# Delta rule: the first inversion levels on the 32x32 diagonal blocks alone, in four row groups of TensorE

## The chip, the cores and the metric

The kernel runs on one core of a Trainium2 chip as one launch. The metric is the device time of the launch in microseconds; its median over three runs of the kernel before is 1773.02 us (1772.75 to 1775.62). The profiled execution, from which every duration below comes, took 1780.3 us.

## The reference, cut to what matters

One step of a hybrid decoder: a projection, softmax attention with forget gates in eight heads, a gated delta rule in four heads of 128 dimensions, an output projection and a feed-forward block, over a prompt of 1024 tokens and 8 single decode tokens. The change touches the delta rule of the prompt. It is computed in chunks in WY form, and each chunk asks for a unit lower triangular system to be solved:

```
kk = jnp.einsum('bhnid,bhnjd->bhnij', kc, kc)
a_mat = jnp.where(strict, bc[..., :, None] * kk * decay, 0.0)
lhs = a_mat + jnp.eye(c, dtype=f32)
rhs = jnp.concatenate([vc * bc[..., None], kc * (bc * jnp.exp(gcum))[..., None]], axis=-1)
sol = lax.linalg.triangular_solve(lhs, rhs, left_side=True, lower=True, unit_diagonal=True)
```

The kernel takes chunks of 128 tokens, so there are 8 chunks for each of 4 heads, and it forms the inverse of each 128x128 matrix I + A instead of solving.

## The kernel before, in words

The program runs in stages: input norms; projection with attention and the page cache interleaved; the delta rule (`gdn`); output projection; feed-forward; final norm. Every instruction's order is written out by hand for each engine, and engines wait for one another by counting semaphores (`need`). PE executes its queue in order.

`gdn` takes the heads in two pairs (0,1 and 2,3). For a pair it forms A transposed (`aT`) and the decayed query-key products (`keys_keys`, `keys_queries`), inverts I + A for 8 chunks of both heads, multiplies the inverse with the keys (`per_chunk` into `wT`), and then walks the 8 chunks in order (`chain`), which carries the state. In the chain of pair 0 the inputs of pair 1 are prepared beside it (`next_inputs`).

The inverse is built by doubling. Level 0 is I minus the entries directly beside the diagonal (`first_inverse`, and its transpose by `turn_first`). At level l the blocks of size 2^l on the diagonal are already inverted, and two products give the off-diagonal block: z = masked A times the inverse, then the inverse times z. Levels 1 to 4 run on whole 128x128 matrices (`invert_levels`, L1826, L1835): GpSimd masks A for each level (`level_mask`, L2091), PE makes z for the 8 chunks, ScalarE copies it out of PSUM (`copy_banks`, L1965), PE makes the second product, VectorE subtracts it (`update`, L2185), PE transposes the new inverse (L1841), and VectorE copies the transpose out (`turned_out`, L2191). The two heads of the pair alternate, and each head is handled in halves of four chunks, so that PE works on one while ScalarE and VectorE work on the other. Levels 5 and 6 (`products_32`, L1784, L1794, L1795; `products_64`, L1806, L1813) use blocks of 32 and 64 alone, in parts of the array. An fp32 matmul appears in the trace as two MATMUL records, each with a LDWEIGHTS record; a transpose appears as one of each.

Before the levels of a pair PE waits for the first inverse and its transpose, for the decayed queries (`q_ready`), and for pair 1 also for the output norms of pair 0 (`orstd_ready`) and its decode states (`sdec_ready`).

## Time and profile before

| what | value |
|---|---|
| median of three runs | 1773.02 us |
| profiled execution, its own time | 1780.3 us |
| its span from first to last instruction | 1778.7 us |
| mean granted TensorE clock | 0.945 |
| PE busy | 1639.4 us, 92% of the span |
| VectorE, ScalarE, GpSimd busy | 54%, 38%, 29% |
| records on PE and on the weight loads | 11055 and 11055 |

The delta rule stands at 657 to 905 us of the span. Instruction code reaches the engines by DMA queues of the kind "instruction"; the page lists 65 packets and 1.06 MB on queue 8 and 48 packets on queue 14. A share of a DMA queue is the time of its packets over the time of all 16 DMA engines, so share x 16 x window, divided by the packets, is the time of one packet.

### The profile page before, as it was taken

To read this page: it belongs to the slowest core of one execution; us is meant where nothing else is said; L and a number is where in the kernel's file an instruction comes from. 1 tells how busy PE (TensorE), PEld (TensorE's weight loads), DVE (VectorE), ACT (ScalarE), POOL (GpSimd) and SP (SyncE) were. 2 spreads that over 40 slices of the span, in tenths; PEclk is the share of its full clock that TensorE was granted. 3 is DMA by queue.
4 is the path that set the end of the run, shared out by engine and by line. 5 is a ranking of instruction groups with operands and counts; after the bars stand their busy time and mean duration, and the time that the engine had idled before them with its cause. 6 is when DMAs were issued, how large, how long until landed. Compare 5 with 4: busy or idle time off the path is not lost. (4 is left out here: it accounts for less than half of the span.)

```text
span 1778.7 us, 30680 instructions
## 1 busy us (share of the span) xinstructions
PE 1639.4 (92%) x11055; PEld 1545.8 (87%) x11055; DVE 958.1 (54%) x1711; ACT 681.3 (38%) x1083; POOL 507.8 (29%) x293
## 2 busy tenths in 40 slices
PE   6998898998998658988979999999999999999998
PEld 6987797797787448868869999999999999999997
DVE  4637648649649755474365454444444445445344
ACT  5424634533633632243353422222222223344344
POOL 5123333233223115132012122222222224445441
PEclk9899998999999868889789999999999999999999
DMA  5334344343453382003043211111111111311122
GB/s 157 103 107 122 111 139 118 110 150 108 120 150 101 98 291 104 2 27 108 4 169 96 84 48 47 47 47 47 47 47 47 47 41 43 119 48 50 41 66 96
DMA packets 213893, 156.06 MB, mean 88 GB/s; under 512 B 23617, under 2 KB 202721, under 8 KB 212848
## 3 DMA queue, kind: packets, MB, share of 16 engines
q1 hardware_dynamic: 168204, 117.85, 21.8%
q10 hardware_dynamic: 45064, 36.68, 6.5%
q8 instruction: 65, 1.06, 0.3%
q14 instruction: 48, 0.39, 0.1%
q0 software_dynamic: 512, 0.07, 0.1%
HBM read 122.90 MB, written 31.83 MB: 87 GB/s over the span
## 5 line engine op out<-in xcount | busy, mean ns | idle before, releaser
L208 PE MATMUL ps<-x_hi,w_hi 128*128 128x344 f32 x1584 | 508.3, 321 | 1.1 <-issue 1.1
L209 PE MATMUL ps<-x_lo,w_hi 128*128 128x344 f32 x1584 | 505.7, 319 | 0.0
L210 PE MATMUL ps<-x_hi,w_lo 128*128 128x344 f32 x1584 | 505.6, 319 | 0.0
L208 PEld LDWEIGHTS ps<-x_hi,w_hi 128*128 128x128 f32 x1584 | 297.6, 188 | 3.0 <-issue 1.4
L210 PEld LDWEIGHTS ps<-x_hi,w_lo 128*128 128x128 f32 x1584 | 298.0, 188 | 0.0
L209 PEld LDWEIGHTS ps<-x_lo,w_hi 128*128 128x128 f32 x1584 | 297.3, 188 | 0.1
L208 PE MATMUL ps<-h_hi,wm_hi 128*128 128x344 f32 x672 | 227.2, 338 | 3.0 <-ACT sqr L1186 1.4
L209 PE MATMUL ps<-h_lo,wm_hi 128*128 128x344 f32 x672 | 218.3, 325 | 0.0
L210 PE MATMUL ps<-h_hi,wm_lo 128*128 128x344 f32 x672 | 218.1, 325 | 0.0
L2502 POOL TENSOR_TENSOR w_lo<-w_raw,w_hi 128x1024 fp32r<-128x1024 f32 x42 | 110.0, 2619 | 371.2 <-ACT w_hi L2670 371.2
L208 PEld LDWEIGHTS ps<-h_hi,wm_hi 128*128 128x128 f32 x672 | 130.0, 193 | 27.7 <-issue 20.0
L2849 DVE TENSOR_TENSOR x_lo<-ffn_act,x_hi 128x2064 fp32r<-128x2064 f32 x36 | 87.1, 2421 | 122.8 <-ACT x_hi L2725 122.8
L2506 POOL TENSOR_TENSOR w_lo<-w_raw,w_hi 128x512 fp32r<-128x512 f32 x44 | 112.0, 2554 | 134.7 <-ACT w_hi L2712 134.7
L2670 ACT ACTIVATE w_hi<-w_raw 128x1024 fp32r<-128x1024 f32 x44 | 46.7, 1060 | 261.9 <-PE ps L210 261.9
L764 POOL TENSOR_TENSOR wm_lo<-wm_raw,wm_hi 128x1024 fp32r<-128x1024 f32 x28 | 70.3, 2512 | 258.5 <-ACT wm_hi L760 258.5
L2811 DVE TENSOR_TENSOR gate_ext<-ps,sums 128x344 f32<-128x344 f32 (+1 forms) x66 | 33.7, 514 | 187.9 <-PE ps L210 187.9
L209 PEld LDWEIGHTS ps<-h_lo,wm_hi 128*128 128x128 f32 x672 | 129.8, 193 | 0.6 <-issue 0.2
L210 PEld LDWEIGHTS ps<-h_hi,wm_lo 128*128 128x128 f32 x672 | 129.5, 193 | 0.0
L2725 ACT ACTIVATE x_hi<-ffn_act 128x2064 fp32r<-128x2064 f32 x36 | 69.4, 1930 | 117.6 <-PE ps L210 117.6
L2822 DVE SCALAR_TENSOR_TENSOR sums<-gate_ext,fconv_f,sums 128x1048 f32<-128x1048 f32 x44 | 99.6, 2264 | 3.3
L1367 POOL TENSOR_TENSOR v_past<-v_past,fox_small 128x1024 f32<-128x1024 f32 x30 | 64.0, 2134 | 101.0 <-DMA v_past<-in_cache_v 101.0
L208 PE MATMUL ps<-mix_hi,w_hi 128*128 128x344 f32 x192 | 62.2, 324 | 10.0 <-DVE mix_lo L2779 10.0
(429 smaller groups left out, 2741.1 us busy)
## 6 DMA issues: line engine op xcount, KB each, us to landing
w_raw<-in_w_up SPq DMA_DIRECT2D x44, 512.0 KB, 3.9
k_past<-in_cache_k SPq DMA_DIRECT2D x256, 64.0 KB, 1.9
v_past<-in_cache_v SPq DMA_DIRECT2D x256, 64.0 KB, 2.0
wm_raw<-in_w_in ACTq DMA_DIRECT2D x28, 512.0 KB, 4.3
w_raw<-in_w_down SPq DMA_DIRECT2D x44, 256.0 KB, 2.7
gdn_scratch<-conv ACTq DMA_DIRECT2D x12, 528.0 KB, 3.4
xT<-x_scratch SPq DMA_DIRECT2D x1, 4128.0 KB, 12.2
x_scratch<-xT SPq DMA_DIRECT2D x8, 516.0 KB
```

Source lines behind the costliest of these rows:

```text
L208: pe.matmul(out, w_hi, a_hi, start=first, stop=False)
L209: pe.matmul(out, w_hi, a_lo, start=False, stop=False)
L210: return pe.matmul(out, w_lo, a_hi, start=False, stop=last)
L764: pool.tensor_tensor(self.w_lo[:, n % 2], self.w_raw[:], self.w_hi[:, n % 2].bitcast(F32), ALU.subtract).then_inc(self.w_split_lo, 1)
L1367: pool.tensor_tensor(vb, vb, probs.unsqueeze(2).broadcast_to([P, 2 * PAGES, FD]), ALU.mult).then_inc(v_weighed.sem, 1)
L2502: pool.tensor_tensor(w_lo[:, i], w_raw[:, i], w_hi[:, i].bitcast(F32), ALU.subtract).then_inc(wu_lo, 1)
L2506: pool.tensor_tensor(unit_slot(w_lo, n), unit_slot(w_raw, n), unit_slot(w_hi, n).bitcast(F32), ALU.subtract).then_inc(wd_lo, 1)
L2670: act.activation(w_hi[:, i], w_raw[:, i], ACT.Copy).then_inc(wu_hi, 1)
L2725: act.activation(v.hi[:, slot:slot + 2], act_t[:, 2 * u:2 * u + 2], ACT.Copy).then_inc(rot_hi, 1)
L2811: ins = dve.tensor_tensor(gate[:, FTAPS - 1 + a:FTAPS - 1 + a + n], ps[:, g, 0:n], rstd[:, a:a + n], ALU.mult)
L2822: ins = dve.scalar_tensor_tensor(out=y, in0=gate[:, i:i + FCONV], scalar=par[:, i:i + 1], in1=y, op0=ALU.mult, op1=ALU.add)
L2849: dve.tensor_tensor(v.lo[:, slot:slot + 2], act_t[:, 2 * u:2 * u + 2], v.hi[:, slot:slot + 2].bitcast(F32), ALU.subtract).then_inc(rot_lo, 1)
```

## The change

Levels 0 to 4 touch only the 32x32 blocks on the diagonal of each matrix. The changed kernel stores these blocks alone: a head's tile is 128 partitions (four blocks below each other) by 8 chunks x 32 columns, 256 columns where there were 1024. ScalarE copies the blocks of A out (`take_quads`), GpSimd masks these (`level_mask` now in three instructions per head), and PE works on blocks of 32x32, one in each of four row groups of the array (`products_16`). Both the inverse and its transpose are updated by products at each level, so the transposes and their copies are gone; PSUM is copied out in one instruction per head and level. Level 5 starts from the compact form. The blocks are then placed into the full inverse, which GpSimd has filled with zeros (`place_quads`, `place_corner`, `upper_quads`). The masks for the compact form are made once at the start of the program, and masks for levels 5 and 6, which were not used, are no longer made.

The diff, cut to its core:

```diff
+QUAD = 32
+QUADS = P // QUAD
...
+            def quads(ap):
+                return ap.rearrange("p l (b i) -> p l b i", i=QUAD)
+
+            masks, idents = quads(v.level_mask[:]), quads(v.ident[:].unsqueeze(1))
+            pool.tensor_tensor(v.quad_mask[:], masks[:, :, 0], masks[:, :, 1], ALU.add)
+            pool.tensor_tensor(v.quad_ident[:].unsqueeze(1), idents[:, :, 0], idents[:, :, 1], ALU.add)
+            for b in range(2, QUADS):
+                pool.drain()
+                pool.tensor_tensor(v.quad_mask[:], v.quad_mask[:], masks[:, :, b], ALU.add)
+                pool.tensor_tensor(v.quad_ident[:].unsqueeze(1), v.quad_ident[:].unsqueeze(1), idents[:, :, b], ALU.add)
...
-        z_mat = [[blocks(a) for a in part(6)], [blocks(a) for a in part(1)]]
-        inv = [blocks(a) for a in part(7)]
+        corner = [part(6), part(1)]
+        compact = [a.rearrange("p (n c i) -> p n c i", n=4, i=QUAD) for a in part(7)]
+        inv_q, invT_q, z_q, a_q = ([a[:, n] for a in compact] for n in range(4))
...
-            return blocks(gc_row[PAIR * pair + s][:]) if l % 2 else blocks(decayT[pair][s])
+            src, n = (gc_row[PAIR * pair + s], 0) if l == MASKED_LEVELS else (decayT[pair][s], l)
+            return src[:, n * NBLK * QUAD:(n + 1) * NBLK * QUAD].rearrange("p (c i) -> p c i", i=QUAD)
+
+        def z_corner(pair, s):
+            return corner[pair][s][64:128, 0:512].rearrange("p (c i) -> p c i", i=64)
+
+        def inv_corner(pair, s):
+            return corner[pair][s][0:64, 512:1024].rearrange("p (c i) -> p c i", i=64)
...
-                need(pe, y0_ready[s], pair, 1)
-                turn(bank, invT[h]).then_inc(y0_turned[s].sem, 1)
+                need(pe, level_ready[s], pair, 1)
+                for c in range(NBLK):
+                    for b in range(QUADS):
+                        mm = pe.matmul(ps[quad(b), bank, c * QUAD:(c + 1) * QUAD], level(pair, s, 0)[quad(b), c], v.quad_ident[quad(b)], start=True, stop=True)
+                mm.then_inc(y0_turned[s].sem, 1)
+
+            def products_16(pair, l):
+                for s, h in heads(pair):
+                    need(pe, level_ready[s], pair, 2 if l < MASKED_LEVELS else 3)
+                    if l > 1:
+                        need(pe, xy_out[s], pair, l - 1)
+                    for c in range(NBLK):
+                        for b in range(QUADS):
+                            mm = pe.matmul(ps[quad(b), 4 * s, c * QUAD:(c + 1) * QUAD], level(pair, s, l)[quad(b), c], inv_q[s][quad(b), c],
+                                           start=True, stop=True)
+                    mm.then_inc(z_done[s].sem, 1)
+                for s, h in heads(pair):
+                    need(pe, z_out[s], pair, l)
+                    for c in range(NBLK):
+                        at = c * QUAD // 2
+                        for b in range(QUADS):
+                            pe.matmul(ps[quad(b), 4 * s + 2, at:at + QUAD // 2], invT_q[s][quad(b), c], halves(z_q[s][quad(b), c], l)[:, :, 0],
+                                      start=True, stop=True)
+                        for b in range(QUADS):
+                            mm = pe.matmul(ps[quad(b), 4 * s + 2, 128 + at:128 + at + QUAD // 2], z_q[s][quad(b), c],
+                                           halves(invT_q[s][quad(b), c], l)[:, :, 1], start=True, stop=True)
+                    mm.then_inc(xy_done[s].sem, 1)
...
                 for l in range(1, MASKED_LEVELS + 1):
-                    for s, h in heads(pair):
-                        for hf in range(2):
-                            n = 2 * (l - 1) + hf
-                            need(pe, level_ready[s], pair, l + 1)
-                            if l > 1:
-                                need(pe, t_out[s], pair, n - 1)
-                            for c in range(4 * hf, 4 * hf + 4):
-                                mm = pe.matmul(ps[:, 4 * s + hf, (c % 4) * P:(c % 4 + 1) * P], level(pair, s, l)[:, c], inv[s][:, c], start=True, stop=True)
-                            mm.then_inc(z_done[s].sem, 1)
-                    for s, h in heads(pair):
-                        for hf in range(2):
-                            n = 2 * (l - 1) + hf
-                            need(pe, z_out[s], pair, n + 1)
-                            zm = z_mat[pair][s]
-                            for c in range(4 * hf, 4 * hf + 4):
-                                at = (c % 4) * P // 2
-                                mm = pe.matmul(ps[:, 4 * s + 2 + hf, at:at + P // 2], zm[:, c], halves(invT[h][:, c], l)[:, :, 1], start=True, stop=True)
-                            mm.then_inc(xy_done[s].sem, 1)
-                    for s, h in heads(pair):
-                        for hf in range(2):
-                            need(pe, xy_out[s], pair, 2 * (l - 1) + hf + 1)
-                            for c in range(4 * hf, 4 * hf + 4):
-                                mm = pe.transpose(ps[:, 4 * s + hf, (c % 4) * P:(c % 4 + 1) * P], invT[h][:, c], v.ident[:])
-                            mm.then_inc(t_done[s].sem, 1)
+                    products_16(pair, l)
...
+            def take_quads(pair, s):
+                need(act, a_ready[s], pair, 1)
+                for b in range(QUADS):
+                    ins = act.activation(a_q[s][quad(b)], blocks(aT[pair][s])[quad(b), :, quad(b)], ACT.Copy)
+                ins.then_inc(a_quads[s].sem, 1)
...
+            def product_out(pair, s, l):
+                need(act, z_done[s], pair, l)
+                need(act, xy_done[s], pair, l - 1)
+                act.activation(z_q[s], ps[:, 4 * s, 0:256].rearrange("p (c i) -> p c i", c=NBLK), ACT.Copy).then_inc(z_out[s].sem, 1)
...
-            def level_mask(pair, s, l):
-                pool.tensor_tensor(level(pair, s, l), blocks(aT[pair][s]), v.level_mask[:, l].unsqueeze(1).broadcast_to([P, NBLK, P]),
-                                   ALU.mult).then_inc(level_ready[s].sem, 1)
+            def level_mask(pair, s, first, end):
+                if end <= MASKED_LEVELS:
+                    out = decayT[pair][s][:, first * 256:end * 256].rearrange("p (l c i) -> p l c i", c=NBLK, i=QUAD)
+                else:
+                    out = level(pair, s, first).unsqueeze(1)
+                n = end - first
+                pool.tensor_tensor(out, a_q[s].unsqueeze(1).broadcast_to([P, n, NBLK, QUAD]),
+                                   v.quad_mask[:, first:end].unsqueeze(2).broadcast_to([P, n, NBLK, QUAD]), ALU.mult).then_inc(level_ready[s].sem, 1)
...
+                    pool.memset(beta_row[h], 0.0).then_inc(inverse_zeroed[s].sem, 1)
+                for s, h in heads(pair):
+                    need(pool, a_quads[s], pair, 1)
                     need(pool, qk_out[s], pair, 1)
-                    level_mask(pair, s, 0)
-                for l in range(1, MASKED_LEVELS + 1):
-                    for s, h in heads(pair):
-                        if l == 1:
-                            need(pool, q_ready[s], pair, 1)
-                        if l == 2:
-                            need(pool, y0_ready[s], pair, 1)
-                        if l >= 3:
-                            need(pool, z_done[s], pair, 2 * (l - 2))
-                        level_mask(pair, s, l)
+                    level_mask(pair, s, 0, 1)
+                for s, h in heads(pair):
+                    level_mask(pair, s, 1, MASKED_LEVELS)
+                for s, h in heads(pair):
+                    need(pool, q_ready[s], pair, 1)
+                    level_mask(pair, s, MASKED_LEVELS, MASKED_LEVELS + 1)
...
+            def first_out(pair, s, bank):
+                need(dve, y0_turned[s], pair, 1)
+                dve.tensor_tensor(inv_q[s], v.quad_ident[:].unsqueeze(1).broadcast_to([P, NBLK, QUAD]),
+                                  ps[:, bank, 0:256].rearrange("p (c i) -> p c i", c=NBLK), ALU.subtract).then_inc(x0_ready[s].sem, 1)
+
+            def update(pair, s, l):
+                need(dve, xy_done[s], pair, l)
+                x = halves(inv_q[s].rearrange("p c i -> p (c i)"), l)[:, :, 0]
+                dve.tensor_tensor(x, x, ps[:, 4 * s + 2, 0:128].rearrange("p (n w) -> p n w", w=1 << l), ALU.subtract)
+                y = halves(invT_q[s].rearrange("p c i -> p (c i)"), l)[:, :, 1]
+                dve.tensor_tensor(y, y, ps[:, 4 * s + 2, 128:256].rearrange("p (n w) -> p n w", w=1 << l), ALU.subtract).then_inc(xy_out[s].sem, 1)
+
+            def upper_quads(pair, s, h):
+                dve.memset(inv_corner(pair, s)[quad(0), :, quad(1)], 0.0)
+                need(dve, inverse_zeroed[s], pair, 1)
+                for b in range(2, QUADS):
+                    dve.tensor_copy(invT[h][quad(b), :, quad(b)], invT_q[s][quad(b)])
...
+                if c in (6, 7):
+                    take_quads(1, c - 6)
...
```

The order on PE at the inversion of pair 0, before: L1755 is `turn_first`, then level 1 to 4 as products (L1826, L1835) and transposes (L1841), then the level with blocks of 32.

```order
L1755 MATMUL ps<-ident,g_ahead 128x128 x16
L1826 MATMUL ps<-g_work,g_ahead 128x128 x16
L1835 MATMUL ps<-g_ahead,g_work 128x64 x16
L1841 MATMUL ps<-ident,g_ahead 128x128 x16
...
L1784 MATMUL ps<-g_work 32x32 x32
L1794 MATMUL ps<-g_work,g_ahead 32x32
L1795 MATMUL ps<-g_ahead,g_work 32x32
```

The same place after: L1806 is `turn_first`, L1816 makes z for both heads of the pair, L1824 and L1827 are the two update products, which alternate in fours for 16 chunks (8 of each of two heads) before the next level's L1816; L1837, L1845 and L1849 are the level with pairs of 32.

```order
L1806 MATMUL ps<-quad_ident,g_work 32x32 x64
L1816 MATMUL ps<-g_work 32x32 x64
L1824 MATMUL ps<-g_work 32x16 x4
L1827 MATMUL ps<-g_work 32x16 x4
...
L1837 MATMUL ps<-g_work 32x32 x32
L1845 MATMUL ps<-g_work 32x32 x16
L1849 MATMUL ps<-g_work 32x32 x8
```

A level of a pair was 16 + 16 matmuls and 16 transposes of 128 rows; it is now 64 + 128 matmuls of 32 rows.

On VectorE at the same place, before: L2177 is `first_inverse`, L2173 `decay_queries`, L2185 `update` and L2191 `turned_out`.

```order
L2158 TENSOR_TENSOR g_work<-ps,g_work 128x512 x8
L2177 TENSOR_TENSOR g_ahead<-ident,g_work 128x1024 x2
L2173 TENSOR_TENSOR g_ahead<-g_ahead 128x1024 x2
L2185 TENSOR_TENSOR g_ahead<-g_ahead,ps 128x128x2 x4
L2191 COPY g_work<-ps 128x128x2 x4
```

After: L2218 is `first_inverse`, L2222 `first_out` (ScalarE's before), L2214 `decay_queries`, L2228 and L2230 the two halves of `update`.

```order
L2199 TENSOR_TENSOR g_work<-ps,g_work 128x512 x8
L2218 TENSOR_TENSOR g_work<-quad_ident,g_work 128x256 x2
L2222 TENSOR_TENSOR g_work<-quad_ident,ps 128x256 x2
L2214 TENSOR_TENSOR g_ahead<-g_ahead 128x1024 x2
L2228 TENSOR_TENSOR g_work<-g_work,ps 128x64x2
L2230 TENSOR_TENSOR g_work<-g_work,ps 128x64x2
```

The work ahead of the decayed queries is a quarter as wide, and one step has come from ScalarE.

## Rows read from the trace of the kernel before

**Rows 1.** Page, parts 1 and 2: busy time, granted clock.

```profile
PE 1639.4 (92%) x11055; PEld 1545.8 (87%) x11055; DVE 958.1 (54%) x1711; ACT 681.3 (38%) x1083; POOL 507.8 (29%) x293
PEclk9899998999999868889789999999999999999999
```

**Rows 2.** Windows; stretch: us, busy us (records) of each engine, clock, DMA, GB/s.

```profile
686.19:724.40 38.21, 38.21 (x320) 38.08 (x320) 16.67 (x49) 10.03 (x22) 16.12 (x7) 0.93 0.00 1
724.40:736.27 11.87, 10.00 (x258) 9.29 (x258) 5.48 (x16) 3.02 (x8) 1.33 (x1) 0.71 0.02 3
805.11:843.60 38.49, 38.49 (x320) 38.33 (x320) 15.66 (x34) 9.55 (x16) 9.42 (x4) 0.92 0.36 125
843.60:855.20 11.60, 9.67 (x260) 9.07 (x260) 5.79 (x16) 3.01 (x8) 0.00 (x0) 0.73 0.01 3
```

**Rows 3.** Timeline, PE, pair 0: start, us, instruction, idle before and releaser.

```profile
680.49 3.68 PE L1755 MATMUL ps<-ident,g_ahead 128*128 128x128 f32 x16 [5.49 <-DVE g_ahead L2177]
686.19 6.50 PE L1826 MATMUL ps<-g_work,g_ahead 128*128 128x128 f32 x32 [2.02 <-POOL g_ahead L2091]
...
724.44 1.28 PE L1784 MATMUL ps<-g_work 32*32 32x32 f32 x64
...
728.99 0.21 PE L1794 MATMUL ps<-g_work,g_ahead 32*32 32x32 f32 x1 [1.55 <-issue]
```

**Rows 4.** Windows around the idle stretch of PE inside level 5, pair 0.

```profile
725.90:727.30 1.40, 1.26 (x116) 1.16 (x116) 0.54 (x2) 0.79 (x3) 0.00 (x0) 1.00 0.09 18
727.30:729.00 1.70, 0.15 (x18) 0.04 (x4) 1.13 (x3) 0.00 (x0) 0.00 (x0) 1.00 0.00 0
729.00:730.00 1.00, 1.00 (x20) 0.96 (x21) 0.66 (x2) 0.00 (x0) 0.00 (x0) 0.69 0.00 0
```

**Rows 5.** DMA queues, 724 to 732 us: GB/s in 40 slices, instruction queue.

```profile
GB/s 0 0 0 0 0 0 0 0 0 0 123 0 0 0 0 0 0 0 0 0 0 0 0 0 0 0 0 0 0 0 82 0 0 0 0 0 0 0 0 0
q8 instruction: 2, 0.03, 2.3%
```

**Rows 6.** Instruction queue: 686 to 725, 838 to 856, 100 to 600 us.

```profile
q8 instruction: 2, 0.03, 0.3%
q8 instruction: 3, 0.05, 1.3%
q8 instruction: 24, 0.39, 0.3%
```

**Rows 7.** Windows: 100 to 600 us, and the tail of pair 1.

```profile
100.00:600.00 500.00, 458.07 (x3024) 397.53 (x3022) 329.11 (x701) 233.34 (x447) 152.86 (x89) 0.96 0.42 122
845.55:850.90 5.35, 3.69 (x135) 3.33 (x125) 3.34 (x8) 1.40 (x4) 0.00 (x0) 0.81 0.02 3
```

**Rows 8.** Timeline, VectorE and GpSimd, ahead of pair 0's levels.

```profile
675.04 1.29 DVE L2158 TENSOR_TENSOR g_work<-ps,g_work 128x512 f32<-128x512 f32 x2 [0.50 <-PE ps L1750]
677.08 4.49 DVE L2177 TENSOR_TENSOR g_ahead<-ident,g_work 128x1024 f32<-128x1024 f32 x2 [0.75 <-POOL g_work L2091]
681.49 2.35 DVE L2173 TENSOR_TENSOR g_ahead<-g_ahead 128x1024 f32<-128x1024 f32 x2
674.70 4.65 POOL L2091 TENSOR_TENSOR g_work<-g_work,level_mask 128x1024 f32<-128x1024 f32 x2 [10.78 <-DVE g_work L2158]
```

**Rows 9.** Timeline, PE and VectorE, ahead of pair 1's levels.

```profile
786.60 7.19 PE L1906 MATMUL ps<-g_work,g_nat 8*128 8x512 f32 x8 [1.81 <-DVE g_work L2245]
793.72 1.97 PE L1755 MATMUL ps<-ident,g_beta 128*128 128x128 f32 x8
795.48 4.72 PE L1911 MATMUL ps<-g_work,ones 128*128 128x344 f32 x12
805.11 6.76 PE L1826 MATMUL ps<-g_work,g_gc 128*128 128x128 f32 x32 [4.92 <-ACT g_work L2007]
783.65 2.89 DVE L2245 TENSOR_TENSOR g_work<-g_nat,ident 8x1024 f32<-8x1024 f32 x1
```

**Rows 10.** Page part 5 and timelines: evictions and updates.

```profile
L1965 ACT ACTIVATE g_work<-ps 128x512 f32<-128x512 f32 x40 | 23.2, 596 | 72.1 <-PE ps L1826 43.5 <-PE ps L1755 28.6
725.16 1.58 ACT L2025 ACTIVATE g_work<-ps 32x256 f32<-32x256 f32 x4 [5.29 <-PE ps L1784]
711.26 0.42 DVE L2185 TENSOR_TENSOR g_ahead<-g_ahead,ps 128x256 f32<-128x256 f32 x1 [2.62 <-PE ps L1835]
```

More of the change, by code:

```diff
@@ L350, in _ @@
             pool.drain()
-            for l in range(7):
+            for l in range(MASKED_LEVELS + 1):
                 b = 1 << l
@@ L2045, in _ @@
                 for s, h in heads(pair):
-                    for p in range(2):
-                        product_out_32(pair, s, p)
+                    place_corner(pair, s)
+                for s, h in heads(pair):
+                    place_quads(pair, s, h)
                 for s, h in heads(pair):
@@ L2287, in _ @@
                 for s, h in heads(pair):
-                    for p in range(2):
-                        update_32(pair, s, h, p)
+                    dve.drain()
+                    upper_quads(pair, s, h)
+                for s, h in heads(pair):
+                    update_32(pair, s, h)
                 for s, h in heads(pair):
```

146 lines of the change are left out of this document (68 added, 78 removed).

## The prediction

> **What bounds the kernel now.** I read the page's busy shares first: PE is busy 92% of the span, at a mean granted clock of 0.945 [rows 1]. The change touches only the inversion in the delta rule, so the second view is the table of windows around it. Levels 1 to 4 take 38.21 us in pair 0 and 38.49 us in pair 1, and PE is busy in all of it, while VectorE, ScalarE and GpSimd are busy for less than half [rows 2]. So PE bounds the levels, and nothing else does; the 320 records a pair run back to back. The tail (levels 5 and 6) takes 11.87 and 11.60 us, with PE busy for 10.00 and 9.67.
>
> The third view is PE's timeline. In level 5 of pair 0 it stops in the middle of a row of matmuls that wait for no semaphore: 1.55 us, released by "issue" [rows 3]. In the 1.40 us before the stop PE had 116 matmul and 116 load records, 232 instructions; in the 1.70 us of the stop only 4 loads began [rows 4]. The DMA view explains it. Two instruction packets run there, one from the slice at 726.0 us and one from the slice at 730.0 us, 1.47 us each (2.3% x 16 x 8 / 2) [rows 5]. The first ends at 727.5 and PE goes on at 729.0; the second begins 1.0 us after PE goes on. Over 500 straight us 24 packets served 3024 + 3022 records, 252 instructions a packet [rows 6, 7]. I read this so: PE works on one block of about 256 instructions while the next is fetched; the fetch is begun about 1 us after a block is entered, takes a packet's time, and the block is usable about 1.5 us later. One block per 4.0 us is then the most that PE can be fed: 64 instructions a us. Nowhere else does this kernel reach that. In the levels PE used 640 instructions in 38 us. The same code in pair 1 shows no such stop: 135 + 125 records took 5.35 us [rows 7], a block per 5.35 us, so the fetch was in time.
>
> **What the change removes and adds on PE.** A level of one head pair was 32 matmuls (two records each) and 16 transposes, 80 records or 160 instructions with their loads. Now it is 64 + 128 = 192 matmuls of 32 rows, 384 records or 768 instructions: exactly three blocks. In array time this is cheap. In level 5, 116 records on four tiles took 1.40 us with one gap in it, and with two tiles 64 records took 1.28 us; so 17 to 24 ns a matmul on four tiles, 3.3 to 4.6 us a level in place of 9.5. Fed at one block per period, a level takes three periods.
>
> The period: 4.0 us as measured with a packet of 1.47 us. The other packets near here are shorter: 0.94 us (0.3% x 16 x 39 / 2) and 1.25 us (1.3% x 16 x 18 / 3) [rows 6]. The mean of the seven is 1.22 us, which gives 4.0 - 1.47 + 1.22 = 3.8 us. The ends are 3.5 us (all packets of 0.94) and 4.1 us. I take 3.8.
>
> Levels 1 to 4 are 3072 instructions, 12 blocks. A block's boundary lies anywhere in the first one, so there are about 11 full periods and some 1.6 us at both ends: 11 x 3.8 + 1.6 = 43.4 us. Before it was 38.21 and 38.49: **5.2 and 4.9 us lost, 10.1 in all.** The handovers between engines lie inside the stops: an eviction of 256 columns by ScalarE is near the 0.40 us of L2025 (596 ns for 512 columns), an update near the 0.42 us of L2185, two of these [rows 10], so about 2 us from z to the next level, in a period where PE is done with its block after 1.1 us, or some 2.2 at the lower clock.
>
> The tail has 448 instructions, 1.75 blocks, where it had 512. Level 6 is unchanged and bound by PE (about 7 of the 11.6 to 11.9 us). Ahead of it level 5 gains the stop of 1.55 us and some shorter evictions, and must wait for one block's arrival, 0 to 3.8 us. I take the tail at no change, between -2 and +2 us a pair.
>
> **What becomes shorter ahead of the levels.** In pair 0 the level-0 masks of GpSimd take 4.65 us for two, VectorE's first inverse 4.49 us for two, its decayed queries 2.35 us, and PE starts at 686.19 [rows 3, 8]. Now both are a quarter as wide: some 0.6 us each, and the first inverse, its transposed twin and the queries come to about 5 us after VectorE's last eviction, which ends at 676.33 (675.04 + 1.29). `turn_first` on PE needs no first inverse. GpSimd's mask for levels 1 to 3 is 768 wide, 1.7 to 2 us a head at 4.65 / 2 for 1024, beside it, and can slow VectorE (2.24 us for what later takes 1.2). So PE starts at 681.5 to 683.3, taken 682.4: **3.8 us gained**. ScalarE's copies of the A blocks, four of about 0.4 us a head [rows 10], run in its idle time.
>
> In pair 1 PE's row ahead of the levels is outer products from 786.60, the second `turn_first` (1.76 us from its start to the next row's), the squares, and the wait for ScalarE until 805.11 [rows 9]. The second `turn_first` moves ahead of the outer products, where PE stands idle for VectorE. VectorE's L2245 ran at 2.89 us beside GpSimd's masks and will again. I take **2.5 us gained**, between 1 and 4. In the chain of pair 0 ScalarE's new copies fall into gaps of nearly 2 us; if a gap is too short it costs at most 1.4 us twice. The masks made once at the start, eight small GpSimd instructions, are hidden behind PE there; if not, about 3 us.
>
> Sum against the profiled 1780.3 us: +10.1 - 3.8 - 2.5 + 0 = +3.8, so 1784.1; on the median of 1773.0 this is **1776.8 us**. The spread of the profiled run over the median (7.3 us) is kept out of it.
>
> **Rivals.** *A, the code is fetched far enough ahead.* The stop at 727.3 was then a single event of another kind. A level would be bound by its handovers and PE's 3.3 to 4.6 us, at the lower clock up to 6.5: 14 to 26 us for four instead of 38. With 3 us at the start and 1.5 at the tail that is 17 to 29 us a pair, 34 to 58 in all; 1727 us, on the other side of my forecast. For it: pair 1 passed the same code without a stop, and 232 instructions came in 1.4 us. Against it: the packets' times fit the stop at both ends, and the stop came after 38 us of slow use, when a deep buffer would have been full. The Trainium skill (Runtime: NRT & Kernel Launch, Instruction fetch mechanics) says that PE's instruction buffer holds 2,048 instructions and that the fetch of the next 256 is mostly hidden; by that, A would be right. The stop in the trace speaks against it.
>
> *B, the fetch is quicker than its one measured case.* With 3.5 us a period, 22 periods give back 6.6 us: 1770 us. For it: two packets at 0.94 us. Decided by whether packets stay under 1 us when PE drains its blocks.
>
> *C, the period is 4.1 us or more and the handovers don't fit into it.* At 4.1 the levels cost 6.6 us more; one late handover of 0.5 us a level adds 4: 1787 us. For it: the only period seen in full was 4.0.
>
> *D, the four tiles don't run side by side.* Then a matmul costs over 60 ns (two tiles at 32 to 40 ns each), a level 12 us, about a period's worth: +7 us at the full clock, 1784, and far more at the lower one. Level 5 on four tiles speaks against it.
>
> **How the numbers follow.** The forecast (feeding bounds, 3.6 to 4.0 us a period) has 0.50, with its own range of 1771 to 1784; A 0.15, B 0.14, C 0.17, D 0.04. The range of 1764 to 1790 leaves out A and the ends of C and D. 0.2% (3.5 us) is about what a measurement can tell from no change. Faster: A, two thirds of B, a tenth of the forecast, 0.29. Within: a third of B, 0.22 of the forecast, 0.27. Slower: the rest, 0.44.
>
> **What would show it.** Right: packets on the instruction queue 3.5 to 4.1 us apart through the levels; PE rows with stops of 2 to 3 us released by "issue", in the middle of rows of matmuls; PE busy for under half of the levels; each level 11 to 12 us; level 1 of pair 0 starting near 682.4. The granted clock would be at its lower level (1.2 GHz) for most of it, as it fell after the stop here (1.00 before, 0.69 in the microsecond after) [rows 4], and would not matter. Wrong: a level under 8 us (A), or stops released by ScalarE or VectorE rather than by issue; starts of the levels where they were would take away the 6.3 us gained.

## The result, and the profile after

The changed kernel took 1793.38 us (median; 1790.94 to 1796.72) against 1773.17 us before, a ratio of 1.0112 (1.0090 to 1.0134). Timed again beside other runs it was 1793.74 against 1778.45 us, 1.008 (1.0065 to 1.0096). It is slower; I had said 1776.8 us, 1764 to 1790. The profiled execution's span is 1789.4 us (its own time 1790.94) where it was 1778.7, so this pair of traces holds 10.7 us of the difference. At PE's landmarks (first record of each step) the delta rule and all behind it grew by 11.8 us; it began 1.1 us earlier.

The page after: the busy row of all engines and the granted clock in 40 slices (to [rows 1]).

```profile
PE 1610.8 (90%) x13647; PEld 1514.6 (85%) x13647; DVE 936.0 (52%) x1691; ACT 676.1 (38%) x1087; POOL 472.7 (26%) x289
...
PEclk9899998999999865685789999999999999999999
```

Windows of levels 1 to 4 and of the tail, pair 0 and then pair 1 (to [rows 2]; columns as there).

```profile
684.32:724.88 40.56, 22.64 (x1525) 21.39 (x1527) 7.08 (x32) 3.89 (x14) 1.01 (x2) 0.50 0.02 5
724.88:738.86 13.98, 11.70 (x252) 11.24 (x243) 6.18 (x19) 5.49 (x14) 1.10 (x1) 0.50 0.01 3
809.30:854.75 45.45, 22.98 (x1531) 21.72 (x1536) 4.46 (x15) 3.07 (x8) 0.00 (x0) 0.50 0.32 108
854.75:867.47 12.72, 11.63 (x248) 11.28 (x240) 5.93 (x17) 5.49 (x14) 0.00 (x0) 0.50 0.02 5
```

PE was busy for all of the levels before; now for 22.6 of 40.6 us, and no engine is busy for more. From landmark to landmark the levels grew by 2.3 and 6.95 us, the tails by 2.4 and 1.9 (the windows of [rows 2] take in 0.2 and 0.8 us of the step behind the tail, so their 11.87 and 11.60 us are 11.6 and 10.8 by landmarks). PE's timeline in level 1 of pair 0 shows what fills the rest (to [rows 3]).

```profile
684.32 1.95 PE L1816 MATMUL ps<-g_work 32*32 32x32 f32 x125 [5.11 <-DVE g_ahead L2214]
...
686.18 0.22 PE L1824 MATMUL ps<-g_work 32*32 32x16 f32 x3
688.24 0.25 PE L1827 MATMUL ps<-g_work 32*32 32x16 f32 x4 [1.83 <-issue]
```

It ran the 128 records of L1816 and the first ones of the second products in 2.1 us, then stopped 1.83 us in the middle of a row that waits for nothing. The groups of this window, by line (busy, mean of one, idle before and what ended it), show the same over all four levels:

```profile
L1824 PE MATMUL ps<-g_work 32*32 32x16 f32 x511 | 15.4, 209 | 6.5 <-issue 6.5
L1827 PE MATMUL ps<-g_work 32*32 32x16 f32 x504 | 14.5, 210 | 6.6 <-issue 6.6
...
L1816 PE MATMUL ps<-g_work 32*32 32x32 f32 x384 | 6.4, 237 | 8.5 <-DVE g_ahead L2214 5.1 <-issue 3.4
...
L2058 ACT ACTIVATE g_work<-ps 128x256 f32<-128x256 f32 x8 | 3.1, 384 | 33.1 <-PE ps L1816 33.1
```

All of PE's idle time inside the levels is "issue", 17.9 us (16.5 in the groups shown, 1.4 in L1816 of level 4); ScalarE waits for PE, never PE for it. The DMA view from 684 to 740 us (GB/s in 40 slices of 1.4 us, then the instruction queue) answers to [rows 5, 6]:

```profile
GB/s 0 12 0 12 0 6 12 0 0 12 0 12 0 0 12 0 12 0 12 0 0 12 0 12 0 0 12 0 12 0 0 12 6 0 12 0 0 0 0 0
...
q8 instruction: 14, 0.23, 1.8%
```

Fourteen packets begin between 685.5 and 732.4 us, one each 3.6 us on the average (13 gaps in 46.8 us). That is the feeding that the prediction rests on. In pair 1 the same view (806 to 856 us) has 12 such packets and this beside them:

```profile
q1 hardware_dynamic: 3088, 4.75, 27.6%
```

Those transfers run from 810 to 825 us. The first code packets there begin 4.5 and 5.9 us apart, the later ones of the levels 3.4 to 3.7 us.

Ahead of pair 0's levels (to [rows 8]) GpSimd's masks and VectorE's operations stand beside each other:

```profile
672.15 1.29 DVE L2199 TENSOR_TENSOR g_work<-ps,g_work 128x512 f32<-128x512 f32 x2 [0.60 <-PE ps L1778]
673.93 1.29 DVE L2199 TENSOR_TENSOR g_work<-ps,g_work 128x512 f32<-128x512 f32 x2 [0.50 <-PE ps L1778]
676.52 5.33 POOL L2133 TENSOR_TENSOR g_work<-g_work,quad_mask 128x256 f32<-128x256 f32 x4 [8.99 <-issue]
677.27 2.90 DVE L2218 TENSOR_TENSOR g_work<-quad_ident,g_work 128x256 f32<-128x256 f32 x2 [2.05 <-POOL g_work L2133]
...
680.09 0.74 DVE L2222 TENSOR_TENSOR g_work<-quad_ident,ps 128x256 f32<-128x256 f32 x2
680.75 3.31 DVE L2214 TENSOR_TENSOR g_ahead<-g_ahead 128x1024 f32<-128x1024 f32 x2
```

Level 5 of pair 0 (first two rows) and of pair 1 has stops of its own:

```profile
727.14 1.59 PE L1837 MATMUL ps<-g_work 32*32 32x32 f32 x53 [1.84 <-issue]
731.14 0.32 PE L1845 MATMUL ps<-g_work 32*32 32x32 f32 x5 [0.44 <-issue]
857.67 0.26 PE L1837 MATMUL ps<-g_work 32*32 32x32 f32 x2 [1.06 <-issue]
```

Ahead of pair 1's levels (to [rows 9]), VectorE, PE, and the windows of the stop, the outer products and the squares:

```profile
784.70 0.41 DVE L2218 TENSOR_TENSOR g_work<-quad_ident,g_work 128x256 f32<-128x256 f32 x1
785.74 2.02 DVE L2218 TENSOR_TENSOR g_work<-quad_ident,g_work 128x256 f32<-128x256 f32 x1 [0.63 <-POOL g_work L2133]
787.69 0.41 DVE L2290 COPY g_nat<-ps 8x256 f32<-8x256 f32 x1
788.17 2.33 DVE L2292 TENSOR_TENSOR g_work<-g_nat,ident 8x1024 f32<-8x1024 f32 x1
```

```profile
790.55 7.19 PE L1936 MATMUL ps<-g_work,g_nat 8*128 8x512 f32 x8 [4.04 <-DVE g_work L2292]
797.67 6.68 PE L1941 MATMUL ps<-g_work,ones 128*128 128x344 f32 x12
809.27 0.97 PE L1816 MATMUL ps<-g_work 32*32 32x32 f32 x56 [4.92 <-ACT g_work L2039]
```

```profile
786.00:790.50 4.50, 0.51 (x60) 0.40 (x45) 4.42 (x4) 1.10 (x1) 3.42 (x2) 0.94 0.01 4
790.50:797.68 7.18, 7.13 (x9) 2.48 (x9) 5.67 (x8) 0.00 (x0) 2.33 (x2) 0.50 0.07 20
797.68:803.60 5.92, 5.92 (x12) 3.56 (x12) 5.82 (x12) 0.94 (x3) 0.00 (x0) 0.50 0.53 155
```

### The profile page after: what moved, and what is told of

The parts are those of the page before. It is cut to its first block and busy times, and to the rows that moved or that the text cites. A ratio compares the mean times of both kernels' runs of the same rounds, so it can differ in the third digit from the quotient of the medians.

```text
span 1789.4 us, 35823 instructions
## 1 busy us (share of the span) xinstructions
PE 1610.8 (90%) x13647; PEld 1514.6 (85%) x13647; DVE 936.0 (52%) x1691; ACT 676.1 (38%) x1087; POOL 472.7 (26%) x289
## 6 DMA issues: line engine op xcount, KB each, us to landing
xT<-x_scratch SPq DMA_DIRECT2D x1, 4128.0 KB, 12.8
```

## The experiments

All times are medians; ratios are to the kernel before, run on the same chip. Segments are between PE's landmarks in each profiled execution, in us (pair 0 / pair 1):

```
kernel             levels 1-4     level 5      turn_rows to pair 1's level 1
before             38.25 / 38.50  4.80 / 4.10  24.5
changed            40.56 / 45.45  7.33 / 6.07  26.0
e5 changed again   41.51 / 45.57  6.78 / 5.79  26.0
e2 half columns    41.78 / 46.33  7.06 / 5.79  26.0
e3 one product     27.26 / 31.94  6.10 / 5.38  26.0
e4 later loads     41.93 / 41.94  6.51 / 6.07  26.0
e6 masks split     42.25 / 46.10  7.61 / 5.79  23.9
e7 all together    26.51 / 28.10  7.20 / 5.92  20.8
e8 half the tiles  15.85 / 17.89  4.70 / 4.80  26.1
e9 128 rows for z  36.29 / 35.94  4.65 / 5.11  20.8
e10 short level 5  41.09 / 49.24  6.24 / 4.62  25.9
e11 64 rows for z  22.77 / 23.53  5.25 / 5.67  20.8
```

**e1: the kernel before again.** No edit.

> The kernel before, unchanged, once more with a profile, because its profiled execution (1780.3 us) stands 7 us above its median (1773.0 us). Every theory expects the inversion windows as they were (38.2 and 38.5 us for levels 1 to 4, 11.9 and 10.8 us for the tail) if the 7 us lie elsewhere; if they lie in the delta rule, the windows or the row ahead of pair 1's levels come out shorter by several us.

Its profiled span is 1776.9 us, and every segment from the delta rule's first transpose on is within 0.5 us of the first trace. What differs between executions (the delta rule begins at 655.7 instead of 657.6 us) lies ahead of it.

**e2: half the columns.** The moving operands of levels 1 to 4 cut to 16 and 8 columns; the other half of these products is left out:

```
-  ps[quad(b), 4*s, c*QUAD:(c+1)*QUAD], level(pair,s,l)[quad(b),c], inv_q[s][quad(b),c]
+  ps[quad(b), 4*s, c*QUAD:c*QUAD+16], level(pair,s,l)[quad(b),c], inv_q[s][quad(b),c,0:16]
   (likewise 16 -> 8 columns in both second products)
```

> The changed kernel with every moving operand of levels 1 to 4 half as wide (16 columns instead of 32 for z, 8 instead of 16 for both updates). It leaves half of the columns of these products out; the number of instructions is the same. Theory FEED (PE is fed one block of 256 instructions per 3.4 to 3.7 us, and this alone sets the levels): levels of pair 0 stay at 40.7 us and of pair 1 at 45.6 us within 1 us, total within 3 us of the changed kernel (ratio to before 1.010). Rival ARRAY (at the lower clock of 1.2 GHz the array's own time and the handovers between PE, ScalarE and VectorE set the levels, and the stops come on top): each block's 1.7 us of array time falls by up to 0.8 us, 24 blocks, 15 to 20 us less: ratio 1.000.

1790.56 us, 1.0068 (1.0044 to 1.0092), and levels of 41.8 and 46.3 us: not shorter at all. The columns don't bound the levels.

**e3: one second product, and a transpose.** PE computes only the transposed inverse; VectorE turns its 32x32 blocks into the other one.

```
-                        for b in range(QUADS):
-                            pe.matmul(ps[..., at:at+16], invT_q[s][quad(b),c], halves(z_q...)[:,:,0], ...)
...
-                dve.tensor_tensor(x, x, ps[:, 4*s+2, 0:128]..., ALU.subtract)
+                dve.drain()
+                dve.transpose(inv_q[s] as 256 columns, invT_q[s] as 256 columns)
```

> The changed kernel, but at levels 1 to 4 PE makes only the update of the transposed inverse (32 matmuls a head in place of 64), and VectorE makes the other by one instruction that transposes all 32x32 blocks of 128x256 (with one drain ahead of it). A level is 512 instructions, two blocks, instead of 768, three blocks. FEED: each level falls by one period of 3.5 us, 8 levels, 28 us: 1793 - 28 = 1765 us, ratio to before 0.995; levels 28 to 31 us a pair. ARRAY: the array's time falls by a third of some 5 us a level, but a transpose of 0.3 to 0.6 us comes into the handover: 8 to 10 us less in all, ratio 1.006.

1762.87 us, 0.9908 (0.9877 to 0.9939), faster than both. A third fewer instructions, and the levels are 0.67 and 0.70 of what they were: 3.4 us a block. PE and VectorE in level 1 (the second fence is VectorE):

```profile
684.45 1.93 PE L1816 MATMUL ps<-g_work 32*32 32x32 f32 x128 [5.19 <-DVE g_ahead L2211]
686.15 0.32 PE L1824 MATMUL ps<-g_work 32*32 32x16 f32 x9
688.19 1.80 PE L1824 MATMUL ps<-g_work 32*32 32x16 f32 x119 [1.72 <-issue]
690.15 0.33 PE L1816 MATMUL ps<-g_work 32*32 32x32 f32 x9 [0.17 <-DVE g_work L2227]
691.98 1.23 PE L1816 MATMUL ps<-g_work 32*32 32x32 f32 x76 [1.50 <-issue]
```

```profile
689.19 0.29 DVE L2225 TENSOR_TENSOR g_work<-g_work,ps 128x128 f32<-128x128 f32 x1 [5.08 <-PE ps L1824]
689.56 0.45 DVE L2227 STREAM_TRANSPOSE g_work<-g_work 128x256 f32<-128x256 f32 x1
```

137 matmul records, a stop, 128, a stop: a block of 256 instructions is 128 such records with their loads, and each brings one stop, whichever line it falls in. The transpose of 128x256 costs 0.45 us.

**e4: the loads of w_out and mix after pair 1's inversion.**

```
             def load_output():
+                for s in range(PAIR):
+                    need(sp, xy_out[s], 1, 7)
```

> The changed kernel with the loads of the output projection (w_raw and mix_raw, 4.8 MB, which run at 812 to 820 us beside the first level of pair 1) held back until pair 1 is inverted. FEED with contention: the instruction packets of pair 1's first level came 4.5 and 5.9 us apart instead of 3.5, so pair 1's levels fall from 45.6 to about 42 us and the total by 3 us (ratio 1.0095), if the loads are still in time for the output projection. Rival, the 5.9 us have another cause (the wait for the masks or the position of the block's boundary): levels of pair 1 stay above 45 us and the total does not fall, or rises by what the late loads cost.

1791.88 us, 1.0078 (1.0050 to 1.0107). Pair 1's levels fell from 45.45 to 41.94 us, as long as pair 0's: the transfers beside them had cost 3.5 us. The kernel's time hardly shows it, 1.5 us below the first timing and within the scatter.

**e5: the changed kernel again**, no edit.

> The changed kernel again, word for word. The first timing gave +20 us over the kernel before, while the profiled executions, cut at PE's landmarks, differ by +11.8 us from the delta rule's first transpose to the end. Theory SCATTER: the other 8 us are executions that differ ahead of the delta rule, code that the change hardly touches; then the difference here is 11 to 16 us (ratio 1.006 to 1.009). Theory UPSTREAM: something of the change (the mask table made at the start, the code's new length) costs 8 us ahead of the delta rule in every execution; then it is 18 to 22 us again, and the delta rule starts later than 656 to 658 us in the profile.

+15.3 us, 1.008: SCATTER. Over the eleven profiled executions of kernels with the changed code ahead of the delta rule, it begins at 653.9 to 661.9 us, mean 657.2; in the two of before, at 657.6 and 655.7. The +20.2 us of the first timing held some 5 us that this one does not. From the delta rule's start to the end this trace takes 1135.7 us where both traces of before take 1121.15: 14.6 of the 15.3 us lie there.

**e6: split masks.**

```
-                    level_mask(pair, s, 1, MASKED_LEVELS)
+                    level_mask(pair, s, 1, 2)
+                for s, h in heads(pair):
+                    need(pool, x0_ready[s], pair, 1)
+                for s, h in heads(pair):
+                    level_mask(pair, s, 2, MASKED_LEVELS)
...
-                    need(pe, q_ready[s], pair, 1)      (ahead of level 1)
```

> GpSimd makes the level-1 masks alone (256 columns, 0.72 us each) ahead of the inversion, and those of levels 2 and 3 only when VectorE has written the first inverse; PE no longer waits for the decayed queries ahead of level 1 (it does ahead of level 4, through the mask). Theory PORT: the start missed my forecast because VectorE's operations (2.90, 3.31 us for two) ran beside GpSimd's 768-column masks; then level 1 of pair 0 starts at 680.0 to 681.5 instead of 684.3, pair 1 gains 1 to 2 us, and the time is 3.5 to 5.5 us below that of the changed kernel. Rival, FEED AT THE START: PE's first block is late whatever VectorE does; then level 1 starts at 683 or later and the levels are longer by what the start gains, 0 to 1.5 us in all.

1786.66 us, 1.0048 (1.0030 to 1.0067), 7.1 below e5 in the medians. VectorE's first inverse for two fell from 2.90 to 1.83 us, and level 1 began 24.0 us after the delta rule's start instead of 27.9 (e5: 27.0):

```profile
675.30 3.17 POOL L2132 TENSOR_TENSOR g_work<-g_work,quad_mask 128x256 f32<-128x256 f32 x4 [9.42 <-issue]
676.04 1.83 DVE L2221 TENSOR_TENSOR g_work<-quad_ident,g_work 128x256 f32<-128x256 f32 x2 [2.53 <-POOL g_work L2132]
...
678.75 0.39 PE L1816 MATMUL ps<-g_work 32*32 32x32 f32 x10 [0.75 <-DVE g_work L2225]
679.79 1.76 PE L1816 MATMUL ps<-g_work 32*32 32x32 f32 x115 [0.65 <-issue]
```

So both theories had a part. PE was let go early and ran into the block's boundary after 10 matmul records. Of 3.0 to 3.9 us gained at the start, the longer levels and tail took 2.0 (against the first trace) or 1.6 us (against e5). In pair 1 the outer products began 2.1 us earlier. The profiled execution as a whole shows hardly any gain: from the delta rule's start to the kernel's end it took 1134.1 us, where the first trace has 1132.9 and e5 1135.7. From the product with the keys to turn_rows it took 47.9 us where those two took 44.4 and 44.8, and the granted clock was 0.50 from 746 to 751 us, where the first trace has 0.80. The medians' 7.1 us is more than the segments explain; that rest stays open.

**e7: all of it.** e3, e4 and e6 in one, the first inverse turned by VectorE too, and VectorE's diagonal blocks for the outer products ahead of its first inverse:

```
-                turn_first (PE) and first_out (VectorE), both pairs
+                dve.transpose(inv_q[s] ..., invT_q[s] ...)    (in first_inverse)
...
-                    first_inverse(1, 0, 2); first_inverse(1, 1, 3)
                 for s, h in heads(pair):
                     decode_diag(pair, s)
+                    first_inverse(1, 0, 2); first_inverse(1, 1, 3)   (behind the loop)
```

> Everything that has helped, or should, in one: one product a level and a transpose on VectorE (as in the third experiment), the first inverse transposed on VectorE too (256 instructions fewer on PE a pair), split masks, w_out loads after the inversion, and ahead of pair 1 VectorE's small diagonal blocks before its first inverse. FEED: a level stays at two periods, 7.0 to 7.3 us; the third experiment's levels of 27.3 and 31.9 us become 27.3 and 28.5, the starts give 3 to 4 us (pair 0) and 2 to 4 us (pair 1), a total of 8 to 12 us below the third experiment's 1762.9, so 1751 to 1755 us, ratio to before 0.986 to 0.989. Rival, HANDOVERS: the chain PE, ScalarE, PE, VectorE is as long as two periods already and less feeding gives nothing beyond the 3.5 us of the loads; then 1757 to 1760 us.

1750.03 us, 0.9835 (0.9815 to 0.9856), 1 us below what FEED said (1751 to 1755); HANDOVERS (1757 to 1760) fell. The outer products of pair 0 began 3.55 us after turn_rows instead of 7.26, and pair 1's levels 20.8 us after it instead of 26.0.

**e8: two of the four row groups.** Both loops over the blocks in e3's levels run over two; half of the inverse is left out.

> The third experiment with row groups 0 and 1 alone in both products of levels 1 to 4 (blocks 2 and 3 of every chunk are left out, so the inverse is wrong in them): 256 instructions a level instead of 512. FEED alone: one period a level, 3.5 to 3.8 us, levels of 14 to 15 us a pair. HANDOVERS: the chain of product, eviction by ScalarE, product, update, drain and transpose by VectorE cannot be passed in one period; from the rows (ScalarE 0.38, VectorE 0.30 + 0.10 + 0.45, semaphores 4 times 0.1 to 0.2, PE 0.6 to 0.9 for 64 instructions at the lower clock, twice, two heads interleaved) I expect 4.5 to 5.5 us a level, 18 to 22 us a pair. In both cases PE's stops by issue become rarer; if a level stays at 7 us, feeding was not what bound the third experiment.

One execution: 1737.5 us, levels of 15.85 and 17.89 us.

```profile
690.73 1.92 PE L1816 MATMUL ps<-g_work 32*32 32x32 f32 x64
692.43 1.90 PE L1824 MATMUL ps<-g_work 32*32 32x16 f32 x64
694.47 2.02 PE L1816 MATMUL ps<-g_work 32*32 32x32 f32 x64
```

A level is one block now and takes 3.74 us (the next row's start) where no stop falls; the four of pair 0 took 15.85 us, of which PE was busy for 14.96, with one stop by issue of 0.40 us in the last. On two row groups 64 records take 1.70 us from start to start, 27 ns each; in e3 128 on four groups take the same 1.70 us, 13 ns each. HANDOVERS in the form expected (18 to 22 us) didn't hold. FEED alone isn't shown by this run either, since array and feeding would both give 3.6 to 3.8 us. What it does show is level 5 at 4.70 and 4.80 us, without a stop by issue in it.

**e9: one matmul of 128 rows for the first product.** The blocks of A stand block-diagonally (`a_diag`), VectorE puts the level's mask on. The rest is e7's kernel, but for GpSimd's masks of the levels, which are gone, and the decayed queries of pair 0, which VectorE makes behind the inversion:

```
-   for b in range(QUADS):
-       pe.matmul(ps[quad(b), 4*s, ...], level(pair,s,l)[quad(b),c], inv_q[s][quad(b),c])
+   pe.matmul(ps[:, 4*s, ...], a_diag[pair][s][:, c], inv_q[s][:, c])
+   dve.tensor_tensor(z_q[s], ps[:, 4*s, 0:256], z_mask[:, l] for every chunk, ALU.mult)
```

> The seventh run's kernel with the first product of levels 1 to 4 in another form: the A blocks stand once in a block-diagonal buffer of 128 columns a chunk (four ScalarE copies a head), a chunk's product is one matmul of 128 rows on the 32 columns that are stored, and the level's mask is put on by VectorE when it takes the product out of PSUM. PE has 8 + 32 matmuls a head and level instead of 32 + 32: 320 instructions a level, 1.25 blocks, where it had 512; GpSimd's masks of levels 1 to 4 are gone. FEED: 1.25 periods of 3.6 us are 4.5 us a level; with the array at its lower clock (two times 0.8 to 1.6 us for the 16 records of a head's first product, 1.8 us for both second ones) up to 5.5 us; 18 to 22 us a pair instead of 26.5 and 28.1, the starts as they are, so 11 to 19 us below the seventh run: 1731 to 1739 us, ratio to before 0.973 to 0.979. Rival, HANDOVERS: VectorE now has two masked evictions, two updates and two transposes a level, 2.5 us and four semaphores in the chain; if that is what ends last a level is 6 to 6.5 us, 24 to 26 us a pair, 1743 to 1748 us. If a level stays at 7 us, neither instructions nor handovers set it.

1766.68 us, 0.9936 (0.9913 to 0.9959), and 9 us a level: every theory missed. PE in level 2:

```profile
691.41 7.00 PE L1821 MATMUL ps<-g_work 128*128 128x32 f32 x32 [0.17 <-DVE g_work L2242]
...
698.35 1.91 PE L1828 MATMUL ps<-g_work 32*32 32x16 f32 x128
```

```profile
682.40:718.69 36.29, 35.36 (x640) 34.76 (x640) 12.02 (x41) 0.81 (x6) 0.00 (x0) 0.50 0.01 2
```

Here the array is the bound, busy for 35.36 of 36.29 us: 219 ns for a record of 128x128 weights and only 32 columns, at a granted clock of 0.50, the lower of its two levels (1.2 GHz). I had put 50 to 100 ns on it. The price goes with the weights and not with the moving columns: with 2 columns a record of 128x128 weights takes 106 ns (1.70 us for 16, to the next row's start) at a granted clock of 1.00, half of the 219 at twice the clock, and in level 6, at 0.50, 64x64 weights with 64 columns take 115 ns.

```profile
735.70 1.84 PE L1924 MATMUL ps<-g_small,g_ahead 128*128 128x2 f32 x16
```

The Trainium skill (TensorE: Matmul & The Clock Gate, Step-by-step: what each phase is for) says that a weight load's time goes with its columns and not with its rows; 219 against 115 ns for 128 against 64 columns agrees with the first half, and since the rows were halved with the columns no run here shows the second.

**e10: a shorter level 5**, one of the two passes of its loop over pairs of row groups.

```
-                        for p in range(2):
+                        for p in range(1):        (both products of level 5)
```

> The changed kernel with level 5 on one of its two pairs of row groups (24 matmuls a head instead of 40: 192 instructions in level 5 where it had 320; the other blocks of level 5 are left out). My forecast had the tails at no change and they lost 2.4 and 1.9 us. STARVED TAIL: level 5 is entered with the block used up, and its time is that of the blocks that must arrive; with half a block less it takes 1.5 to 2.2 us less (5.3 instead of 6.8 to 7.3 us in pair 0, 4.0 to 4.5 instead of 5.8 to 6.1 in pair 1). Rival, CLOCK OR HANDOVERS: level 5 is longer because PE is at its lower clock or because of ScalarE's and VectorE's new copies (place_corner, upper_quads); then 32 matmuls of 15 to 20 ns less make 0.5 to 0.7 us.

The other blocks of level 5 are left out. One execution, 1794.27 us: level 5 took 6.24 and 4.62 us, 0.5 to 1.1 us less than in the changed kernel's two traces in pair 0 and 1.2 to 1.5 in pair 1. That lies between the two theories and settles nothing alone. Pair 1's levels, whose code is the changed kernel's, took 49.24 us here, with code packets 6.5 and 6.4 us apart beside the loads: what the loads cost differs by up to 4 us between executions.

**e11: two matmuls of 64 rows for the first product.**

```
-       pe.matmul(ps[:, 4*s, ...], a_diag[pair][s][:, c], inv_q[s][:, c])
+       for b in (slice(0, 64), slice(64, 128)):
+           pe.matmul(ps[b, 4*s, ...], a_diag[pair][s][b, c, b], inv_q[s][b, c])
```

> As the ninth run, but a chunk's first product is two matmuls of 64 rows on the two diagonal 64x64 tiles in place of one of 128 rows. The ninth run's rows: 32 records of 128x128 took 7.00 us at a granted clock of 0.5 (219 ns each), so the array, its weights above all, bound that product. Level 6 in the same trace has 29 records of 64x64 in 3.35 us on one tile, 115 ns each; on two tiles side by side 58 ns. A level has 64 such records (3.7 us) and 128 small ones (1.8 us): ARRAY 5.5 us; 384 instructions, 1.5 periods: FEED 5.4 us. Both say 21 to 23 us a pair in place of the seventh run's 26.5 and 28.1 and the ninth's 36: 1740 to 1745 us, ratio to before 0.978 to 0.981. Rival, SUM: feeding and the array's time do not overlap where PE's stops end with a handover, and VectorE's chain adds; then 7 us or more a level, and the seventh run's kernel (1750 us) stays the fastest.

1741.12 us, 0.980 (0.9782 to 0.9818): as computed, and the fastest kernel here that leaves nothing out (e8 leaves out half of the blocks). PE in a level, and the window of pair 0's levels:

```profile
686.22 3.62 PE L1822 MATMUL ps<-g_work 64*64 64x32 f32 x64 [0.17 <-DVE g_work L2243]
...
689.77 1.90 PE L1829 MATMUL ps<-g_work 32*32 32x16 f32 x128
```

```profile
680.60:703.40 22.80, 21.86 (x770) 21.26 (x772) 12.07 (x41) 0.82 (x6) 0.00 (x0) 0.50 0.02 5
```

64 records of 64x64 on two tiles take 3.55 us (to the next row's start), 55 ns each, half of one tile's 115. PE is busy for 21.9 of the 22.8 us, so the array bounds these levels, and feeding, at 1.5 blocks of 3.6 us, 5.4 us a level, lies just below their 5.7.

## Why the prediction was wrong

By its own steps, against the profiled pair (forecast +3.8, measured +10.7 in the span and +11.8 from the delta rule's start on):

**Feeding bounds the levels: right.** A matmul on four tiles is cheap, a block of 256 instructions is not. Shown by e2 (half the columns, same time), e3 (two thirds of the instructions, 0.67 and 0.70 of the time) and the stops after each 128 matmul records. Rival A, the deep instruction buffer of the Trainium skill (Runtime: NRT & Kernel Launch, Instruction fetch mechanics), fell with them: 1727 us did not come, and fetching is not mostly hidden where a block is used up in 1.8 us. Rival D fell with e8: twice the records in the same 1.70 us when four tiles work instead of two.

**The period, 3.8 us: near.** Measured 3.6 us in pair 0 (rival B had 3.5, but with packets under 1 us; they took 1.15 on the average, 1.8% x 16 x 56 / 14), and with a quiet DMA in pair 1 too (e4: 41.94 us / 12 = 3.5). In pair 1 of the changed kernel the loads of w_out and mix, 4.75 MB, stretched it to 3.8 on the average. So the levels cost 2.3 + 6.95 = 9.25 us, where I had 5.2 + 4.9 = 10.1. The sum is near, its halves are not (5.2 and 4.9): that packets of code share the DMA engines with the loads is what rival C priced without naming the cause, and e4 puts 3.5 us on it (more in e10's execution).

**"PE starts at 681.5 to 683.3, taken 682.4: 3.8 us gained": failed.** Levels began at 684.32; counted from the delta rule's start 0.8 us are gained. I had priced VectorE's part at about 5 us behind its last eviction. It took from 675.2 to 684.1: 1.3 us until GpSimd's first mask, 0.7 for that mask, then 2.90, 0.74 and 3.31 us, slow while the 768-column masks, about 2 us each ((5.33 - 2 x 0.72) / 2), ran beside them. I had named that slowing and left it about 1 us (5 us behind 676.33 is 681.3, taken 682.4). It cost 3.0: alone, these operations take 0.41 us for an inverse and 1.21 for the queries of a head, so 0.82 and 2.42 for two. GpSimd's late start is a second part that I had not seen: head 0's queries, the last thing that its first mask waits for, left VectorE at 673.4 (672.15 + 1.29), and the mask began at 676.5 after idle time put down to "issue"; in the kernel before it began 0.2 us after them, and in pair 1 of the changed kernel too. Why it was late was not tried, and in e6 and e7 it still is. The row of the kernel before, head 0's queries (the mask is in [rows 8]):

```profile
673.25 1.29 DVE L2158 TENSOR_TENSOR g_work<-ps,g_work 128x512 f32<-128x512 f32 x2 [0.55 <-PE ps L1750]
```

e6 shows the mechanism (2.90 to 1.83 us, PE let go 3.0 to 3.9 us earlier), and shows also what no term of mine had: there the stage that is bound by feeding took back about half of what the stage ahead of it had gained.

**"I take 2.5 us gained" in pair 1: failed, it lost 1.5.** The outer products waited for VectorE, whose first inverse (2.02 us) and diagonal block (2.33 us) ran beside the same masks: turn_rows to outer is 7.26 us instead of 5.96. The change had also moved work ahead of them: it calls the first inverse of pair 1's second head before the diagonal blocks, 2.6 us there (785.12 to 787.76), where the kernel before had it behind them:

```profile
788.10 1.21 DVE L2177 TENSOR_TENSOR g_beta<-ident,g_work 128x1024 f32<-128x1024 f32 x1
```

I had no term for that. The removed turn_first gave 1.76 back. Then the twelve matmul records of the squares took 6.68 us where [rows 9] have 4.72. PE had stood still from 786.5 to 790.5, and the granted clock was 0.50 in the windows from 790.5 to 803.6; before, it was 0.50 in the window of the outer products and back at 0.80 in that of the squares (795.5 to 801 us). Split masks alone (e6) made turn_rows to outer 5.13 us; with the diagonal blocks first as well (e7) it is 3.55, and the stretch from turn_rows to the levels 5.1 us shorter than in the changed kernel. How much of the rest is the clock's was not tried apart.

**"I take the tail at no change": failed, 2.4 + 1.9 us lost.** Level 5 took 7.33 and 6.07 us instead of 4.80 and 4.10. It has fewer instructions than before but is entered with the block used up, so it pays for the arrival, which I had bounded by 3.8 us and then set off against a stop that goes. Its rows show stops by issue of 1.84 and 0.44 us in pair 0 and 1.06 in pair 1. With the same new copies and the same lower clock, level 5 has no such stop and takes 4.70 and 4.80 us in e8 and 4.65 and 5.11 in e9, in whose levels PE is busy for 94 and 97% of the time; it takes 7.20 and 5.92 in e7, where PE is busy for 60% and waits for its code. e11 lies between them, 5.25 and 5.67 us with stops of 0.17 and 0.70: its PE is busy for 96%, but it uses up a block in 3.8 us, hardly slower than the next one comes. So the arrival costs about 2.6 us in pair 0 and 1.0 to 1.3 in pair 1. Two smaller parts make up the rest. The old stop of 1.55 us was worth only 0.7 us: pair 1 had none and took 4.10 us, of which PE waited 1.00 for VectorE:

```profile
847.71 0.67 PE L1806 MATMUL ps<-g_work 64*64 64x64 f32 x8 [1.00 <-DVE g_beta L2198]
```

And 4.7 to 5.1 us without a stop, against that 4.10, is 0.6 to 1.0 us for the lower clock and the new copies together, which were not told apart; I had said that the clock would not matter.

**Behind pair 1's inversion 2.7 us came back** (w to chain 1.7, chain to turn_rows 1.0), for which I had no term. In executions of one kernel this stretch comes in two lengths (to the chain 11.1 and 12.8 us, from there to turn_rows 19.6 and 20.6, in the changed kernel's two), and e5 has the same two as the kernel before. So the 2.7 us belong to the scatter and not to the change.

Together: 3.0 and 4.0 us at the starts, 4.3 at the tails, -0.9 in the levels, -2.7 behind, +0.3 at the end: 8.0 us between +3.8 and +11.8. With that sum my forecast would have been 1785 us, still 8.6 us short of the first median. Some 5 us of that are in the first timing and not in the second (+20.2, +15.3), and stay open. The last 3 to 4 us are for the most part the 2.7 us above, which the first trace of the changed kernel happened to get back and e5 did not.

The range failed for a reason of its own: the two gains ahead of the levels, 6.3 us together, had one condition in common, that VectorE isn't slowed, and the bounds took them as independent.

## What to carry to other kernels

Count PE's instructions before its array time: small tiles multiply them, and above some 70 a microsecond (256 in 3.6 us here) PE waited for its code here, also in the stage that follows. The best shape balances the two: 64x64 tiles for one product and 32x32 for the other gave 5.7 to 5.9 us a level, where 32x32 alone gave 6.6 to 7.0 and 128x128 with 32x32 gave 9.0 to 9.1. And a gain ahead of such a stage is priced by what the engines beside it are doing at that moment, and not taken in full: in e6 the stage took half of it back. Last, read the whole diff for calls that changed places on an engine's queue, and price these too.

## What the runs showed of the hardware

- Code packets of 16 KB come one per 3.3 to 3.9 us while PE empties its blocks; while 4.75 MB of other transfers pass, they come 4.5 and 5.9 us apart (6.5 and 6.4 in e10).
- Four 32x32 tiles really work side by side: 13 ns a matmul record on four row groups, 27 ns on two, at the lower clock.
- A matmul record of few moving columns costs its weights: at a granted clock of 0.50, 219 ns with 128x128 (32 columns), 115 ns with 64x64 (64 columns) and 55 ns on two such tiles side by side (32 columns); at 1.00, 106 ns with 128x128 (2 columns).
- The granted clock is 0.50 in all of the changed kernel's levels, in which PE is busy for little more than half of the time, and also in those of e9 and e11, in which it is busy for 97 and 96%.
- VectorE transposes the 32x32 blocks of 128x256 in 0.45 us, which replaced 64 matmul records a head and level.
- VectorE's operation on two SBUF operands took 2.02 us beside a GpSimd mask and 0.41 us alone; the one that reads PSUM (0.74 us for two) was not slowed. The Trainium skill (GPSIMD Engine Reference, Specifications) says that GpSimd shares its ways to SBUF with VectorE and contends with VectorE instructions that have two SBUF inputs; these rows agree.
